# Eighty rows of one weight slot moved to GpSimd's DMA queue

### What is the reference?

```python
h = rms_norm(x, attn_norm)
q, k, v, f_logit, u, cv, cb, cc, g = split(h @ w_in)
y_a = forgetting_attention(q, k, v, f_logit, b_forget) @ w_proj_attn
y_b = multiscale_pool(u, pool_w, pool_scale) @ w_proj_pool
y_c = short_gated_conv(cv, cb, cc, conv_w) @ w_proj_conv
gates = sigmoid(g + b_gate)
x = x + (gates[0] * y_a + gates[1] * y_b + gates[2] * y_c) @ w_out
h = rms_norm(x, ffn_norm)
a, b = split(h @ w_gate_up)
x = x + (silu(a) * b) @ w_down
return rms_norm(x, final_norm)
```

### What does the change do?

SyncE now brings only rows 0 to 47 of `("down", 1)`. GpSimd, behind its first power and as soon as the same place is free, issues eight pairs: a read of six rows of 32 bytes (from `row_vecs`, into a new tile `turns` that nothing uses), and then ten rows of 8 KB of the slot. It waits for the eight short reads before it goes on to its second power. TensorE waits for both parts of the slot.

```diff
+UNEVEN, EVEN_ROWS, GROUP, SKIPPED = ("down", 1), 48, 10, 6
...
-        stat = keep("stat", 64)
+        stat, turns = keep("stat", 64), keep("turns", (P - EVEN_ROWS) // GROUP * 8)
...
+                if (what, i) == UNEVEN:
+                    sp.dma_start(slot_cols(what, i, 0, cols)[0:EVEN_ROWS, :], dram[what][i, 0:EVEN_ROWS, 0:cols]
+                                 ).then_inc(landing(n)[0], 16)
+                    continue
...
             nc.gpsimd.tensor_tensor(st(R2), st(VAR2), st(POWER), ALU.pow).then_inc(x2_root, 1)
+
+            n = INDEX[UNEVEN]
+            pool.wait_ge(*slot_free(n))
+            for g, first in enumerate(range(EVEN_ROWS, P, GROUP)):
+                nc.gpsimd.dma_start(turns[0:SKIPPED, g * 8:(g + 1) * 8], dram["row_vecs"][0:SKIPPED, 0:8]).then_inc(turned_in, 16)
+                nc.gpsimd.dma_start(slot_cols(*UNEVEN, 0, PLAN[n][2])[first:first + GROUP, :],
+                                    dram[UNEVEN[0]][UNEVEN[1], first:first + GROUP, 0:PLAN[n][2]]).then_inc(uneven_in, 16)
+            pool.wait_ge(turned_in, 16 * len(range(EVEN_ROWS, P, GROUP)))
+
             pool.wait_ge(x3_var, 1)
...
                 pe.wait_ge(*landing(INDEX[what, i]))
+                if (what, i) == UNEVEN:
+                    pe.wait_ge(uneven_in, 16 * len(range(EVEN_ROWS, P, GROUP)))
```

More of the change, by code:

```diff
@@ L308, in hybrid_rows @@
         CUTS = last_cuts(z)
-        row_vecs_in, out_away = sem("row_vecs_in"), sem("out_away")
+        row_vecs_in, out_away, uneven_in, turned_in = sem("row_vecs_in"), sem("out_away"), sem("uneven_in"), sem("turned_in")
         def freed(n):
```

### What did one profiled run look like?

The page is one execution under the profiler, slowest core; times in us unless marked ns, Lnnn a source line. Parts: engine busy times, 40 slices in busy tenths (PEclk is TensorE's granted clock), DMA queues, the critical chain, the costliest instruction groups (busy, mean ns, idle before and its releaser), DMA issues.

```text
span 234.2 us, 2410 instructions; the slowest of 8 cores (230.9 to 234.2 us)
## 1 busy us (share of the span) xinstructions
PE 199.8 (85%) x963; PEld 102.6 (44%) x963; DVE 67.5 (29%) x130; ACT 64.2 (27%) x109; POOL 21.2 (9%) x32
## 2 busy tenths in 40 slices
PE   0399799999999999999999988999867666856892
PEld 0378476365466888534257433333212222211351
DVE  0573355687179430407502412001001001000002
ACT  2584614867289320017060002030101001000102
POOL 7209941000000000000000000000000000000000
PEclk9999999999999999999999999999999999799998
DMA  6999999999999999999999999999999999999951
GB/s 164 298 321 339 347 326 341 355 336 355 339 334 355 332 341 316 344 341 326 302 334 341 354 340 355 340 347 337 343 334 352 336 342 302 340 341 351 327 189 45
DMA packets 11834, 75.33 MB, mean 322 GB/s; under 512 B 1320, under 2 KB 1576, under 8 KB 4016
## 3 DMA queue, kind: packets, MB, share of 16 engines
q1 hardware_dynamic: 11824, 75.19, 94.9%
HBM read 74.92 MB, written 0.26 MB: 321 GB/s over the span
## 4 chain that ended last, share of the span: by engine, by line
PE 47%; issue 37%; DMA 5%; POOL 4%; DVE 2%; ACT 2%; SPq 1%; POOLq 0%; ACTq 0%; DVEq 0%
PE bank L478 20%; PE bank L488 6%; DMA x_all<-in_x_rest 5%; POOL squares_sum L446 4%; PE bank L493 3%; PE bank L492 3%; PE bank L491 3%; PE bank L490 3%; PE bank L662 2%; PE bank L631 2%; ACT x_hi L763 1%; PE bank L650 1%; DVE root_diag L944 1%; PE bank L673 1%; PE bank L585 1%
## 5 line engine op out<-in xcount | busy, mean ns | idle before, releaser
L478 PE MATMUL bank<-ring,h_t 128*64 128x512 f32 (+1 forms) x160 | 33.4, 557 | 7.8 <-DMA ring<-in_b 5.3
L478 PE MATMUL bank<-ring,win_t 128*64 128x512 f32 x128 | 28.4, 596 | 0.0
L478 PEld LDWEIGHTS bank<-ring,h_t 128*64 128x64 f32 x160 | 10.5, 136 | 29.3 <-issue 15.0
L488 PE MATMUL bank<-w_hi,x_hi 128*128 128x512 f32 x32 | 14.1, 441 | 10.7 <-DVE w_lo L921 10.7
L919 DVE TENSOR_TENSOR w_lo<-ring,w_hi 128x512 fp32r<-128x512 f32 x24 | 16.0, 691 | 7.4 <-ACT w_hi L778 7.3
L921 DVE SCALAR_TENSOR_TENSOR w_lo<-ring,x_all,w_hi 128x512 fp32r<-128x512 f32 x16 | 12.7, 814 | 17.6 <-ACT w_hi L778 17.5
L736 PE MATMUL bank<-ring,hidden_t 128*64 128x512 f32 (+1 forms) x64 | 13.4, 550 | 3.9 <-DMA ring<-in_down 3.8
L478 PEld LDWEIGHTS bank<-ring,win_t 128*64 128x64 f32 x128 | 8.8, 137 | 17.1 <-issue 17.1
L1127 DVE SCALAR_TENSOR_TENSOR hidden<-bank,stat,silu 128x512 f32<-128x512 f32 (+1 forms) x3 | 2.1, 707 | 48.1 <-PE bank L478 48.1
L778 ACT ACTIVATE w_hi<-ring 128x512 fp32r<-128x512 f32 x24 | 14.5, 632 | 2.3 <-PE bank L493 1.5
L778 ACT ACTIVATE w_hi<-ring,x_all 128x512 fp32r<-128x512 f32 x16 | 11.2, 717 | 10.2 <-PE bank L491 7.5
(11 more groups left out here) (176 smaller groups left out, 249.1 us busy)
## 6 DMA issues: line engine op xcount, KB each, us to landing
ring<-in_gate SPq DMA_DIRECT2D x12, 1024.0 KB, 25.4
ring<-in_a SPq DMA_DIRECT2D x6, 1024.0 KB, 25.5
ring<-in_b SPq DMA_DIRECT2D x6, 1024.0 KB, 28.0
ring<-in_down SPq DMA_DIRECT2D x5, 1024.0 KB, 32.3
ring<-in_qcb SPq DMA_DIRECT2D x4, 1024.0 KB, 20.7
ring<-in_cvcc SPq DMA_DIRECT2D x4, 1024.0 KB, 22.8
ring<-in_proj SPq DMA_DIRECT2D x4, 1024.0 KB, 26.4
ring<-in_a SPq DMA_DIRECT2D x4, 768.0 KB, 30.2
```

The source lines that it names most:

```text
L478: mm = nc.tensor.matmul(banks[bank][half_rows(a), 0:width], lhs(k), slot_cols(what, k // 2, (k % 2 * 2 + a) * width, width), start=k == 0 ...
L488: nc.tensor.matmul(out, r_hi, c_hi, start=k == 0, stop=False)
```

### How fast was the old version?

| what | us or share |
|---|---|
| time, median of 3 (lowest to highest) | 237.1 (236.6 to 238.15) |
| profiled execution, its time | 235.93 |
| its span, slowest core (all cores 230.9 to 234.2) | 234.2 |
| share of the span: TensorE, DMA queue of SyncE | 85%, 94.9% |
| read from HBM | 74.92 MB, at 321 GB/s over the span |

### Did it help?

Change in run time: +2.6%.

The kernel became slower: 243.44 us (median of 6 runs, 242.3 to 244.6) against 237.13 us, a ratio of 1.0256 with a 95% interval of 1.0222 to 1.029. The two profiled executions stand 8.7 us apart (244.6 against 235.93), the medians 6.3.

The account below looks back on a forecast made before the run. The prediction took the stream of weights through 16 full DMA engines as the bound. It expected a stream 1.9 us shorter, counted on 1.4 us of that, and forecast 235.7 us, between 234.3 and 238.2 us.

Parts of the forecast that it names:

- What bounds the kernel: Where the slot is used: the stream of weights, with 16 DMA engines full at 348 GB/s and TensorE waiting for slots.
- the price of a row: In the weight stream, an 8 KB row takes 0.38 us, at 348/16 = 21.8 GB/s for each engine.
- The aim of the dealing: Across the DMA engines: ten carry 11 rows instead of 8, plus 1.1 us; the other six 3, minus 1.9 us.
- the six spared engines: Engines given 3 rows by the short reads; if late ones, stream 1.9 us shorter; if not, kernel ends 1.1 us later.
- GpSimd's work was hidden: On GpSimd: it waits 83.6 us, and a slot takes 32.3 us to land, with far more time before use.

### Why was the prediction wrong?

The change cost 2.6%, 243.44 against 237.13 us, where 235.7 us was forecast, 238.2 us as the far end of the range, and a tenth as the chance of slower by over 1%.

**What bounds the kernel was right.** TensorE waits for weights in the late stages (1.2 and 1.1 us before two slots of the last stage, after the change), and the DMA engines are full. So what slowed the stream ended up in the time.

**The step that failed is the price of a row.** The prediction took 0.38 us for a row of 8 KB, the usual rate shared among 16 engines, whatever transfer the row belongs to, and only counted how many rows each engine gets. That was right for whole slots, 0.39 us in the late stages of the kernel before. But the cut over rows made all rows dearer while such a transfer ran: rows of 8 KB took 0.46 to 0.51 us, and rows of 6 KB of slots that the change doesn't touch 0.44 instead of 0.30 us. The stream fell from 338 to 241 GB/s for 18 us while GpSimd's ten-row transfers landed, and from 337 to 249 GB/s for 8 us while SyncE's 48 rows ran, with the engines full throughout.

**The main cause is that each of the new transfers covers a block of neighbouring rows, where a whole slot's transfer covers all 128.** Two pairs of kernels that differ in nothing but which rows a transfer holds show it. With the slot in sixteen GpSimd transfers of eight neighbouring rows the kernel took 247.58 us, with eight rows four apart in each 239.74 us, and the rate while they ran was 233 against 330 GB/s. With eight such GpSimd transfers beside 64 rows on SyncE it was 244.99 against 241.81 us. It needs no second queue: with both parts, 48 and 80 rows, on SyncE's queue the kernel took 239.15 us, and the rate fell from 345 to 230 GB/s as the engines came to them.

How neighbouring rows hold engines up is not seen in the trace. They also lie side by side in HBM, and no run moved one without the other. The kernel before speaks against HBM: its last pieces are stretches of 512 to 128 KB there, spread over all 128 rows in SBUF, and their packets of 4, 2 and 1 KB took 0.19, 0.09 and 0.05 us, the usual price by size. The Trainium skill ("DMA: Bandwidth & Descriptors", section "The descriptor swizzle") states that in a transfer of 128 partitions each engine writes eight partitions of one SBUF port. By the Trainium skill ("SBUF — State Buffer", section "Door 1: The DMA port swizzle"), eight neighbouring partitions such as 64 to 71 lie behind two ports, and eight that are four apart, such as 64 to 92, behind eight. Engines that queue for two ports would give what was measured, and the two pairs agree with it; no record here names a port.

**A smaller second cause is that the pieces are many and small.** Sixteen GpSimd transfers of rows four apart still cost 1.3%, and eight cut over columns, with all 128 rows in each, 1.2%; whether the number or the size counts was not separated. With the sixteen of rows four apart hardly any throughput was lost, as the mean engine was done at 225.3 us against 225.1 before, but the last one at 229.3 against 226.8 us. How the 2.6% of the change divide between the two causes was not measured by itself. In its profiled execution the last load was complete 8.1 us later than before (mean of the 8 cores): 6.0 us because the mean engine was late, and 2.1 us because the last engine was further behind it.

**The aim of the dealing was not reached.** The prediction hoped for 1.9 us if the six spared engines were the late ones, and feared 1.1 us if they were not. Both were small beside the loss. Without the short reads, which were to make the dealing uneven, the kernel took 242.54 us, still 2.2% over the kernel before. Which engines got the rows was not seen; the sixteen parts of the last load were done further apart after the change, the last 3.8 us behind the mean one instead of 1.7.

**GpSimd's work was hidden, as forecast.** It still waited 67.7 us before its last piece, and a second queue costs nothing by itself: with the whole slot in one GpSimd transfer the kernel took 237.02 us, a ratio of 0.9993 (0.9966 to 1.0019).

### What carries over to other kernels?

Where a stream of loads bounds the kernel, let every transfer cover all 128 rows; a piece of the bytes is better cut over columns, and in few pieces, than over rows. Here the stream ran at 364 GB/s where SyncE's 384 KB were columns of all rows, and at 249 GB/s where they were 48 rows. Look at the GB/s row beside the DMA share: here the share stayed at 1.0 through both dips and hid them. Before the load of DMA engines is evened out by the row, ask which rows are under way at the same time.

### What did the runs show that was not expected?

- After each dip the stream ran above its usual rate for some 6 us, 412 and 388 GB/s on one core, and on all eight cores at about the same time after their own starts (372 to 416 and 386 to 404, where the kernel before has 310 to 358 and 343 to 365). No run shows why.
- Small transfers can leave the throughput nearly whole and still cost: the sixteen of rows four apart took 239.74 us, against 236.6 us for the kernel before run beside them, and the last engine was done 2.5 us later while the mean one was 0.2 us late.
- With sixteen transfers of neighbouring rows the cores came apart, with spans of 236.6 to 245.8 us, while the kernel before has 230.9 to 234.2 us.
